# Stick-breaking attention: scores issued for two tiles at a time, low-query products on 64 rows each

**Trace summary.** One profiled execution on the slowest core, in us unless ns is written; L12 is line 12 of the kernel. 1 busy time (PEld: TensorE's weight loads), 2 busy tenths in 40 slices (PEclk: granted clock), 3 DMA queues, 4 the chain that ended last, 5 costly groups with the idle time before them and its releaser, 6 DMA issues.

```text
span 1467.3 us, 23505 instructions
## 1 busy us (share of the span) xinstructions
PE 1373.0 (94%) x7794; PEld 1164.0 (79%) x7794; DVE 1039.4 (71%) x1467; ACT 892.3 (61%) x1927; POOL 582.9 (40%) x481
## 2 busy tenths in 40 slices
PE   5999888999999999998989999999999999999978
PEld 4887776888888888898868998778887777777767
DVE  4766665677687675454777778888788898888921
ACT  6743333555555456335767777777777877877821
POOL 2120000211102102234576564766656776565732
PEclk9999999999999999999999999999999999999999
DMA  7125556555555546597878866665755654445533
GB/s 276 38 101 217 224 198 195 152 144 159 164 156 149 161 138 163 160 280 199 228 224 228 244 170 171 201 181 174 220 152 169 197 180 120 119 130 152 175 119 108
DMA packets 267534, 254.37 MB, mean 173 GB/s; under 512 B 22448, under 2 KB 198184, under 8 KB 266648
## 3 DMA queue, kind: packets, MB, share of 16 engines
q1 hardware_dynamic: 267416, 252.88, 58.1%
HBM read 165.84 MB, written 87.16 MB: 172 GB/s over the span
## 4 chain that ended last, share of the span: by engine, by line
PE 40%; issue 6%; POOL 4%; ACT 3%; DVE 2%; DMA 2%; SPq 1%; POOLq 0%; ACTq 0%; DVEq 0%
PE bank L2151 6%; PE c_turn L2118 6%; PE bank L2152 6%; PE bank L2153 6%; PE c_o L2131 4%; PE c_score L2106 4%; PE c_score L2107 3%; PE c_o L2132 3%; POOL c_weight L1930 2%; ACT cache_k_rows L1959 1%; PE bank L2166 1%; DMA gateT<-c_part 1%; ACT f_keep L1956 1%; ACT c_w_hi L1967 1%; POOL c_o_in L1937 1%
## 5 line engine op out<-in xcount | busy, mean ns | idle before, releaser
L1930 POOL TENSOR_TENSOR c_weight<-cache_k_rows,f_kept 128x512 f32<-128x512 f32 (+2 forms) x320 | 306.3, 985 | 72.7 <-PE c_turn L2118 65.6
L104 PE MATMUL bank<-XH,w_w_hi 128*128 128x512 f32 (+1 forms) x736 | 278.1, 378 | 1.9 <-DVE XL L522 1.9
L2039 DVE TENSOR_TENSOR_SCAN f_kept<-f_keep,f_kept,c_score 128x513 f32<-128x513 f32 x192 | 245.3, 1277 | 38.4 <-ACT cache_k_rows L1959 31.8
L106 PE MATMUL bank<-XH,w_w_lo 128*128 128x512 f32 (+1 forms) x736 | 259.7, 353 | 0.0
L105 PE MATMUL bank<-XL,w_w_hi 128*128 128x512 f32 (+1 forms) x736 | 258.8, 352 | 0.0
L1967 ACT ACTIVATE c_w_hi<-c_turn 128x512 fp32r<-128x512 f32 (+1 forms) x320 | 171.7, 537 | 102.9 <-PE c_turn L2118 99.5
L2047 DVE TENSOR_TENSOR c_w_lo<-c_turn,c_w_hi 128x512 fp32r<-128x512 f32 (+1 forms) x320 | 191.5, 598 | 59.0 <-ACT c_w_hi L1967 56.0
L1959 ACT ACTIVATE cache_k_rows<-c_score 128x512 f32<-128x512 f32 (+2 forms) x320 | 173.3, 542 | 39.1 <-POOL c_weight L1930 38.9
L1956 ACT ACTIVATE f_keep<-c_score 128x512 f32<-128x512 f32 (+2 forms) x320 | 171.3, 535 | 9.5 <-PE c_score L2109 6.1
L2118 PE MATMUL c_turn<-ident,c_weight 128*128 128x128 f32 x1088 | 172.8, 274 | 4.3 <-POOL c_weight L1930 3.2
L2118 PEld LDWEIGHTS c_turn<-ident,c_weight 128*128 128x128 f32 x1088 | 133.9, 141 | 36.7 <-POOL c_weight L1930 6.8
(11 more groups left out here) (257 smaller groups left out, 2949.2 us busy)
## 6 DMA issues: line engine op xcount, KB each, us to landing
f_k<-k_parts SPq DMA_DIRECT2D x80, 256.0 KB, 4.2
f_v<-v_parts SPq DMA_DIRECT2D x80, 256.0 KB, 2.8
w_w_raw<-in_w_in SPq DMA_DIRECT2D x35, 512.0 KB, 4.6
f_q<-q_parts SPq DMA_DIRECT2D x64, 256.0 KB, 5.1
v_parts<-b_vpart SPq DMA_DIRECT2D x16, 512.0 KB, 3.5
c_gate_in<-gateT SPq DMA_DIRECT2D x32, 256.0 KB, 3.6
c_o_in<-oT SPq DMA_DIRECT2D x32, 256.0 KB, 4.3
f_w_raw<-in_w_out SPq DMA_DIRECT2D x16, 512.0 KB, 4.2
```

What stands on the lines that cost most here:

```text
L104: pe.matmul(out, w.hi[n][:, dt, :], xh, start=(dt == 0), stop=False)
L106: last = pe.matmul(out, w.lo[n][:, dt, :], xh, start=False, stop=(dt == DT - 1))
L1930: pool.tensor_tensor(weight[:, u.number % 2, j, 0:n], take[:, j, 0:n], kept[:, j, 1:n + 1], ALU.mult).then_inc(weighted, 1)
L2039: dve.tensor_tensor_scan(kept[:, j, down], keep[:, c % 2, down], score[c % 2][:, 0:1].to_broadcast([P, n]), above, ALU.mult, ALU.bypass).t ...
```

**Starting point.**

| what | before |
| --- | --- |
| time, median (us) | 1465.42 |
| time of the profiled execution (us) | 1469.21 |
| span of the profiled execution (us) | 1467.3 |
| granted TensorE clock, mean | 0.986 |
| PE busy (us, share of the span) | 1373.0, 94% |
| DVE busy | 1039.4, 71% |
| ACT busy | 892.3, 61% |
| POOL busy | 582.9, 40% |
| first to last score product (us) | 658.7 to 1389.8 |

**Computes.**

```python
T, HEADS, HEAD_DIM = 2048, 8, 64
def stick_breaking(q, k, v, q_pos, k_pos):
    z = jnp.einsum('bqhd,bkhd->bhqk', q, k) * (HEAD_DIM ** -0.5)
    mask = k_pos[None, :] < q_pos[:, None]
    log_keep = jnp.where(mask, jax.nn.log_sigmoid(-z), 0.0)
    after = lax.cumsum(log_keep, axis=3, reverse=True) - log_keep
    w = jnp.where(mask, jnp.exp(jax.nn.log_sigmoid(z) + after), 0.0)
    return jnp.einsum('bhqk,bkhd->bqhd', w, v)
```

**Modification.** Scores are made for two tiles in every odd slot, of tiles c+7 and c+8. The high-query product keeps its 128 rows. The low-query product is by the key's high part alone, over 64 rows: rows 0 to 63 for the first tile, rows 64 to 127 for the second, and for that the key's high part is loaded once more into rows 64 to 127 of a new buffer. Sigmoids and scan move one slot later.

```diff
@@ -1410,6 +1410,7 @@
         self.keep, self.kept = sb("keep", [P, 2, SB + 4]), sb("kept", [P, QB, SB + 4])
         self.cleared = sem("cleared")
         self.k = [sb(f"k{n}", [P, SB], F32R) for n in range(3)]
+        self.k_low_rows = sb("k_low_rows", [P, 3, SB], F32R)
         self.v = [sb(f"v{n}", [P, QB, P], F32R) for n in range(3)]
         self.x_in = [sem(f"x_in{b}") for b in range(NSB)]
         self.q_in = [sem(f"q_in{e}") for e in range(2)]
@@ -1432,6 +1433,8 @@
 
     def load_k(self, sp, s, u):
         sp.dma_start(f32(self.k[u.number % 3][:]), s.k_parts_all[u.source]).then_inc(self.k_in[u.number % 3], 16)
+        sp.dma_start(f32(self.k_low_rows[HD:P, u.number % 3, :]), s.k_parts_all[u.source, 0:HD])\
+          .then_inc(self.k_in[u.number % 3], 16)
 
     def load_v(self, sp, s, u):
         sp.dma_start(f32(self.v[u.number % 3][:]).rearrange("p j c -> p (j c)"),
@@ -2013,8 +2016,8 @@
                     finish(UNITS[number - 1])
                 if 0 <= c < SB_SLOTS:
                     back_hi(c)
-                if 0 <= c + 8 < SB_SLOTS:
-                    sigmoids(c + 8)
+                if 0 <= c + 7 < SB_SLOTS:
+                    sigmoids(c + 7)
                 for m in m_steps(c, M_HI):
                     mixed_hi(m)
                 for j in splits(c):
@@ -2077,8 +2080,8 @@
                 if c == -8:
                     dve.wait_ge(flow.cleared, 1)
                 number, n = divmod(c, QB)
-                if 0 <= c + 7 < SB_SLOTS:
-                    scan(c + 7)
+                if 0 <= c + 6 < SB_SLOTS:
+                    scan(c + 6)
                 if n == 3 and 1 <= number <= len(UNITS) and UNITS[number - 1].last:
                     finish(UNITS[number - 1])
                 if 0 <= c < SB_SLOTS:
@@ -2093,21 +2096,26 @@
 
         @block.tensor
         def _(pe):
-            def front(c):
-                u, j = UNITS[c // QB], c % QB
-                after(pe, take_ready, c - 1)
-                after(pe, scanned, c - 1)
-                if j == 0:
+            def front_pair(c):
+                u, first = UNITS[c // QB], c % QB
+                if first == 0:
                     if u.diagonal:
                         pe.wait_ge(flow.q_in[u.e], 32 * (u.head // 2 + 1))
-                    pe.wait_ge(flow.k_in[u.number % 3], 16 * (u.number // 3 + 1))
-                n = u.width(j)
-                out, keys = score[c % 2][:, 0:n], flow.k[u.number % 3][:, 0:n]
-                pe.matmul(out, flow.q[u.e][:, 0, P * j:P * j + P], keys, start=True, stop=False)
-                last = pe.matmul(out, flow.q[u.e][:, 1, P * j:P * j + P], keys, start=False, stop=not u.diagonal)
-                if u.diagonal:
-                    last = pe.matmul(score[c % 2][:, n - P:n], s.ident_r[:], s.causal_r[:], start=False, stop=True)
-                last.then_inc(scored, 1)
+                    pe.wait_ge(flow.k_in[u.number % 3], 32 * (u.number // 3 + 1))
+                keys = (flow.k[u.number % 3][0:HD], flow.k_low_rows[HD:P, u.number % 3, :])
+                for e in range(2):
+                    j, n = first + e, u.width(first + e)
+                    after(pe, take_ready, c + e - 1)
+                    after(pe, scanned, c + e - 1)
+                    pe.matmul(score[e][:, 0:n], flow.q[u.e][:, 0, P * j:P * j + P], flow.k[u.number % 3][:, 0:n],
+                              start=True, stop=False)
+                    if u.diagonal:
+                        pe.matmul(score[e][:, n - P:n], s.ident_r[:], s.causal_r[:], start=False, stop=False)
+                for e in range(2):
+                    j, n = first + e, u.width(first + e)
+                    rows = slice(e * HD, (e + 1) * HD)
+                    pe.matmul(score[e][:, 0:n], flow.q[u.e][rows, 1, P * j:P * j + P], keys[e][:, 0:n],
+                              start=False, stop=True).then_inc(scored, 1)
 
             def turn(c):
                 u, n = UNITS[c // QB], c % QB
@@ -2173,8 +2181,8 @@
                 sample.tensor(pe, c)
                 if 0 <= c < SB_SLOTS:
                     turn(c)
-                if 0 <= c + 8 < SB_SLOTS:
-                    front(c + 8)
+                if c % 2 and 0 <= c + 7 < SB_SLOTS:
+                    front_pair(c + 7)
                 for p in pieces[EARLY:]:
                     for nth, slot in enumerate(p.slots):
                         if slot == c:
```

**After the run.** The edit cost 17.1% of the run time.

The changed kernel took 1717.67 us against 1465.42: a ratio of 1.171 (95% interval 1.168 to 1.174), 252 us slower. The forecast was the right way, 1588 us, and its range ended at 1650.

What follows compares the result with a forecast made beforehand. TensorE was busy nearly throughout, but the pair's chain of scan, products, sigmoids and copy was to bind, the freed product only lengthening TensorE's wait. 110 us for full pairs plus 13 for diagonal ones: 1465 + 123, about 1588 us, between 1520 and 1650.

Steps and rivals of the forecast that it cites:

- the next pair waits for the whole of the pair before: Attention stage: nothing of a pair can be read until the pair before is wholly scanned; before, scanning and filling alternated buffers.
- the chain of a full pair: 512-wide tiles: products, sigmoids, copy, sigmoids and scan take 4.9 us per pair, 5.5 with the copy's wait; two slots took 4.14.
- The price of 1.15 us: Time added per full-width pair, between 0.8 and 1.4 us; 96 pairs cost 110 us.
- The product term: First link of the full pair's chain: about 0.65 us of products, 0.23 plus the 0.40 of a row.
- sigmoids and copy: Chain links on ScalarE: two sigmoids of 0.60 us each, the turned slot's copy 0.60, the second tile's two sigmoids 1.2.
- upper figure of 5.5: Full pair's chain when the copy waits some 0.6 us for TensorE to pass projection, mix and next turns: 5.5 us.
- the 64 diagonal pairs: Pairs of diagonal units, with narrower sigmoids and scans: 0.2 us more each, 13 us.
- half-row products run at once: TensorE: removes about one 0.2 us product per pair, 32 us at best; if TensorE stays the bound, 1434 us (over 2% faster: 0.05).

**Why the prediction was right in direction and too small.**

**The main cause of the 252 us is the chain that the pairing makes, and in it the place of the second tile's sigmoids.** TensorE can't finish the scores of a pair until the pair before is wholly scanned, and the second tile's sigmoids stand in ScalarE's list behind a copy that waits for TensorE's projection, mix and turns. With the pair unchanged and only the sigmoids and scans of both tiles put next to each other, the kernel took 1512.06 us: about 205 us of the loss came back. With the pair kept and all products on 128 rows it still took 1666.38 us; with the half rows and no pairing, 1553.32. With the wait for the scan taken away, by a scan that reads another tile, the pair took 1548.89 us, 14 us more than the kernel before with that scan (1535.00). So pairing is the main part.

The forecast added 110 us for the 96 full pairs (two tiles of 512 keys) and 13 us for the 64 pairs on the diagonal (narrower tiles), 123 in all. Measured between the ends of the scans, it was 165 and 82 us.

- *That the next pair waits for the whole of the pair before, with the copy in the chain.* Right, and it decided the direction. TensorE's idle time for a scan rose from 12 to 182 us, and the timeline of a clean full pair (one without a drop of the clock) shows every link that was foretold.
- *That the chain of a full pair is 4.9 to 5.5 us against 4.14 for two slots before, and 96 of them cost 1.15 us each, 110 us.* Right in kind, mis-sized: they lost 1.72 us each, 165 us. A clean pair took 5.83 us, the median was 6.03 and the mean 6.34; before, the mean was 4.62, and the 4.14 were read from clean slots. The price of 1.15 us was taken between a chain without the copy's wait for TensorE and one with it; the wait is there, 0.72 us in the clean pair. The product term was foretold as 0.65 us and measured 1.08: left out were 0.15 us for the scan's signal, 0.17 us between the starts of the products (0.40, not 0.23; 0.31 with full rows too) and 0.10 us of the longer last product (0.50, not 0.40). Against that, sigmoids and copy were counted at the 0.60 us of a row, but begin some 0.49 us apart, so the sum held 0.3 us too much there. That its upper figure of 5.5 came so near 5.83 is in part luck.
- *That the 64 diagonal pairs, with narrower sigmoids and scans, cost 0.2 us each, 13 us.* This step failed: they lost 82 us, 1.3 us each, and of the two terms it is the further off: by 69 us, the one of the full pairs by 55. With the sigmoids of both tiles put next to each other, 75 of the 82 us came back, so the copy between them is most of the cost here too (the clock, better in that run, has a part in the 75). The copy and the turns in a diagonal pair's chain belong to earlier tiles, often 512 wide, and TensorE's passage through projection, mix and turns doesn't shrink with the pair. In a diagonal pair of the changed kernel, without a drop of the clock, the first sigmoids take 0.28 and 0.27 us and then ScalarE waits 1.42 us for the turns:

```profile
1547.26 0.28 ACT L1959 ACTIVATE f_keep<-c_score 128x128 f32<-128x128 f32 x1 [1.61 <-PE c_score L2117]
...
1547.44 0.27 ACT L1962 ACTIVATE cache_k_rows<-c_score 128x128 f32<-128x128 f32 x1
...
1548.49 0.60 PE L2126 MATMUL c_turn<-ident,c_weight 128*128 128x128 f32 x4
...
1549.13 0.60 ACT L1970 ACTIVATE c_w_hi<-c_turn 128x512 fp32r<-128x512 f32 x1 [1.42 <-PE c_turn L2126]
...
1549.62 0.38 ACT L1959 ACTIVATE f_keep<-c_score 128x256 f32<-128x256 f32 x1
```

  What was won by the narrow sigmoids was waited for right behind them: TensorE begins its turns 1.23 us after the first sigmoid, 1.17 in the clean full pair. That pair took 4.65 us; pairs of its widths took 3.91 on average before.
- *That half-row products run at once and free some 32 us of TensorE, which only lengthens its wait.* They do run at once, but nothing came off. The passage to them and back costs more than the product that is saved: the high product, the two low ones and the next product take 1.17 us from start to start, where four full ones in the same place take 1.00. With the pairing left in place, full rows were some 50 us faster (1666.38 us).
- *The clock was left out.* With TensorE's new waits its granted clock in the attention stage fell from 0.99 to 0.94: 113 us at the lower level, 10 before. With TensorE kept busy in the waits, the clock stood at 0.98 and the time fell by 1%, 15 us; from the pairs that a low stretch falls in, it is some 31 us, an estimate. It is a small part.

What is left with the sigmoids together, some 45 us over the kernel before, was not taken apart. The half rows, at 0.17 us in a full pair and 0.18 or 0.23 in a diagonal one (medians of the distances against those with full rows), would make some 29 us of it, an estimate; pairing with the sigmoids together and full rows, which would show it, was not run.

**What to carry to other kernels.**

Work that is batched in one engine's list must be batched in the lists of those that consume it: a second item left one slot behind takes everything that stands between into its chain. When a chain is costed, take each link's width from the tile that it works on, not from the tile that waits for it. A saving on an engine is to be read from start-to-start distances, with the products ahead and behind.

**What the hardware showed unexpectedly.**

A change between products of 128 and of 64 rows cost TensorE time on both sides: at 512 columns the high product, the 64-row one and the two products behind begin 0.40, 0.43 and 0.34 us apart, and 0.32, 0.23 and 0.23 in the kernel before. It is the same with one 64-row product as with two side by side. The Trainium skill, "TensorEngine Tiling (Array Packing)", section "Key Properties", says that a change of tiling mode drains TensorE and that tiles work in parallel; this case's traces fit the first by the distances above, though no row shows a drain itself, and agree with the second by the common start of the two.

A scan whose second, unused operand moved from PSUM to SBUF, and nothing else, slowed itself and GpSimd's products of two SBUF tiles: in the kernel before with that edit the scan of 513 columns took 1683 ns in place of 1277, GpSimd's weights 1434 in place of 985, and the kernel 68 us more. GpSimd's weights of the kernel before, and below them the groups of that run:

```profile
L1930 POOL TENSOR_TENSOR c_weight<-cache_k_rows,f_kept 128x512 f32<-128x512 f32 (+2 forms) x320 | 306.3, 985 | 72.7 <-PE c_turn L2118 65.6 <-DVE f_kept L2039 4.4 <-ACT cache_k_rows L1959 2.7
```

```profile
L1930 POOL TENSOR_TENSOR c_weight<-cache_k_rows,f_kept 128x512 f32<-128x512 f32 (+2 forms) x320 | 450.4, 1434 | 28.2 <-PE c_turn L2118 23.2 <-DVE f_kept L2039 4.4
L2039 DVE TENSOR_TENSOR_SCAN f_kept<-f_keep,f_kept,ident 128x513 f32<-128x513 f32 x192 | 323.2, 1683 | 33.4 <-ACT cache_k_rows L1959 29.4 <-issue 2.8 <-POOL c_weight L1930 0.3
```

The time goes where both engines run at once: the 20 scans of that run beside which no GpSimd instruction ran took 1274 ns on average, the other 172 took 1731. In the kernel before it made no difference (1278 and 1277).

The Trainium skill, "SBUF — State Buffer", section "Who interferes with whom", says that a VectorE instruction with two SBUF inputs contends with a GpSimd one that reads SBUF; these rows agree.
